# Side jobs of an MLP's up projection ordered and spaced differently, and low halves of its down projection made on GpSimd

### What does this kernel compute?

```python
def _mlp(h, w1, b1, w2, b2):
    return jnp.square(jax.nn.relu(h @ w1 + b1)) @ w2 + b2

# after the mixing sub-layer, for the latent stream xl (1, 2048, 1024):
hl2 = _modulate(xl, mod_l[3], mod_l[4])
xl = _layernorm(DEEPNORM_ALPHA * xl + mod_l[5] * _mlp(hl2, w_mlp1[l], b_mlp1[l], w_mlp2[l], b_mlp2[l]),
                ln_post_g[l, 1], ln_post_b[l, 1])
```

### Which lines change?

Four things change. (1) The jobs of the up stage: before, the rows came first, two in each u from 2 to 9 (at the products 1 and 5), then the mixings, one in each u from 10 on and two in u = 14. After, all mixings come first and then the rows, and the 36 jobs are spread evenly over the 28 steps u = 1 to 14 and 17 to 30, all at product 5; so eight of the steps have two jobs, one right after the other. (2) The low halves of the down stage's operands from the second block on (42 subtractions of 128x2048) are made by GpSimd and no longer by VectorE. (3) At the middle of the up stage (from u = 15 to 16) the operand splits come one product earlier, and at its end the splits of the first two down operands come behind those of the activations. (4) SyncE issues some stores and loads in another order around the two seams.

```diff
     def mix_in(q):
-        return (ld_cm[q % 2], 32 * (q // 2 + 1)) if q < 4 else (ld_cm[0], 64 + 32 + 16 * NTILE + 32 * (q - 3))
+        return (ld_cm[q % 2], 32 * (q // 2 + 1)) if q < 4 else (ld_cm[0], 32 * (q - 1))
...
-    SPLIT = 2
-    WORK = [("row", n) for n in range(NTILE)] + [("mix", q) for q in range(4, MIX)]
-    SLOTS = [(u, i) for u in range(SPLIT, SPLIT + NTILE // 2) for i in (1, 5)] + [(u, 5) for u in range(10, UH - 1)] + [(UH - 2, 1)] + [
-        (u, 5) for u in range(UH + 1, NU - 1)]
-    WORK_AT = dict(zip(sorted(SLOTS), WORK))
-
-    def steps(q):
-        return 4 * q + (2 * NTILE if q >= 4 else 0)
+    WORK = list(range(4, MIX + NTILE))
+    FREE = [u for u in range(1, NU - 1) if u not in (UH - 1, UH)]
+
+    def jobs(u):
+
+        n = FREE.index(u) if u in FREE else None
+        return [] if n is None else WORK[n * len(WORK) // len(FREE):(n + 1) * len(WORK) // len(FREE)]
...
     def split_op(r, i):
-        return op_s, 7 * r + i + 1
+        return (op_s[0], 7 * r + i + 1) if r < 3 else (op_s[1], 7 * (r - 3) + i + 1)
...
# load_a, SyncE
             if r == 0:
                 sp.wait_ge(st_left, LEFT0 + 16 * NTILE)
-                sp.wait_ge(*mix_out(MIX - 1))
                 for z in stored(UH):
                     sp.wait_ge(*z)
...
# the up stage, SyncE
-            if u == UH:
-                sp.wait_ge(up_s, up_at[u - 1, 6] + 1)
-                load_h(1, 6)
...
-            if u == NU - 1:
-                load_a(0)
-                load_a(1)
-                for i in range(2):
-                    sp.wait_ge(up_s, up_at[u, i] + 1)
-                    load_w2(0, i)
             if u:
                 store_mixed(u - 1)
+            if u == UH:
+                sp.wait_ge(up_s, up_at[u - 1, 6] + 1)
+                load_h(1, 6)
             if seam:
                 sp.wait_ge(up_s, up_at[u, 2] + 1)
                 load_h(1, 2)
             if u == NU - 1:
-                for i in (2, 3):
+                load_a(0)
+                load_a(1)
+                for i in range(4):
                     sp.wait_ge(up_s, up_at[u, i] + 1)
                     load_w2(0, i)
-                    load_a(i)
+                    if i in (1, 3):
+                        load_a(2 + i // 3)
...
# up_turn, VectorE (ScalarE's in the same way)
-            if p >= 4:
-                w, n = up_order[p - 4]
+            if (u, i) != (UH - 1, 0) and p - 3 >= 0:
+                w, n = up_order[p - 3]
                 if w == UH - 1:
                     low_op(1, n)
...
-            if (u, i) in WORK_AT:
-                kind, n = WORK_AT[u, i]
-                mix(n) if kind == "mix" else keep_left(n)
+            if i == 5:
+                for x in jobs(u):
+                    mix(x) if x < MIX else keep_left(x - MIX)
...
# down_turn, VectorE
-            if p >= 2:
-                w, n = down_order[p - 2]
-                if w + 1 < NV and fresh(w + 1):
-                    low_op(loaded(w + 1), n)
...
# the end of the up stage, VectorE (ScalarE's in the same way)
         for p in range(SEAM):
             up_turn(p)
             if p >= SEAM - LOOK2:
-                if p != SEAM - 2:
-                    low_op(2, (p + LOOK2 - SEAM) // 2)
                 low_a(p - (SEAM - LOOK2))
+        low_op(2, 0)
+        low_op(2, 1)
         down_turn(0)
...
# load_mix, GpSimd
             if q >= 2:
-                pool.wait_ge(*(mix_out(q - 2) if q < 4 else (st_left, LEFT0 + 16 * NTILE) if q == 4 else mix_out(q - 1)))
+                pool.wait_ge(*mix_out(q - 2 if q < 5 else q - 1))
...
# load_row, GpSimd
             if n == 0:
-                pool.wait_ge(*mix_out(2))
-                pool.wait_ge(z_s, NTILE)
-                for s in range(2):
-                    pool.wait_ge(st_hf[s], 16 * 4 * 4)
+                pool.wait_ge(*mix_out(MIX - 1))
...
# GpSimd, new
+        def low_op(r, i):
+            pool.wait_ge(op_hi, 7 * r + i + 1)
+            nc.gpsimd.tensor_tensor(opl[i][:], opf[i][:], oph[i][:].bitcast(F32), ALU.subtract).then_inc(op_s[1], 1)
...
# the down stage, GpSimd
         for v in range(1, NV):
+            if v + 1 < NV and fresh(v + 1):
+                for i in range(7):
+                    low_op(loaded(v + 1), i)
```

More of the change, by code:

```diff
@@ L742, in tail_programs @@
         "wo_scaled", "wo_hi", "wo_lo", "step", "y_hi", "y_lo", "wo_used", "proj", "z", "proj_read", "mv_done", "std", "rows"))
-    xT, evict, op_hi, op_s, mix_s = tx.sem("xT"), tx.sem("evicted"), tx.sem("op_hi"), tx.sem("op_lo"), tx.sem("mixed")
+    xT, evict, op_hi, op_s, mix_s = tx.sem("xT"), tx.sem("evicted"), tx.sem("op_hi"), (tx.sem("op_vector"), tx.sem("op_pool")), tx.sem("mixed")
     w_mix, w_hi, w_lo, up_s, snap, gat, relu_s, sq_s, pair_s = (tx.sem(n) for n in (
@@ L1080, in low_op @@
             dve.wait_ge(op_hi, 7 * r + i + 1)
-            nc.vector.tensor_tensor(opl[i][:], opf[i][:], oph[i][:].bitcast(F32), ALU.subtract).then_inc(op_s, 1)
+            nc.vector.tensor_tensor(opl[i][:], opf[i][:], oph[i][:].bitcast(F32), ALU.subtract).then_inc(op_s[0], 1)
         def mixed(u):
@@ L1141, in mix @@
             nc.vector.tensor_tensor(t[:, 0], b12, b11, ALU.subtract).then_inc(mix_s, 1)
-            dve.wait_ge(mix_s, steps(q) + 1)
+            dve.wait_ge(mix_s, 4 * q + 1)
             nc.vector.tensor_tensor(b12, b22, b12, ALU.subtract).then_inc(mix_s, 1)
             nc.vector.tensor_tensor(t[:, 1], b22, t[:, 0], ALU.subtract).then_inc(mix_s, 1)
-            dve.wait_ge(mix_s, steps(q) + 3)
+            dve.wait_ge(mix_s, 4 * q + 3)
             nc.vector.tensor_tensor(b21, b21, t[:, 1], ALU.subtract).then_inc(mix_s, 1)
         def keep_left(n):
-            dve.wait_ge(ld_cm[0], 64 + 32 + 16 * (n + 1))
+            dve.wait_ge(ld_cm[0], 32 * (MIX - 2) + 32 + 16 * (n + 1))
             nc.vector.tensor_tensor(cm[0][:, 0, :], cm[0][:, 0, :], cm[0][:, 1, :], ALU.mult).then_inc(mix_s, 1)
-            dve.wait_ge(mix_s, 16 + 2 * n + 1)
+            dve.wait_ge(mix_s, 4 * MIX + 2 * n + 1)
             nc.vector.tensor_tensor(cm[0][:, 0, :], cm[0][:, 0, :], ag[:], ALU.add).then_inc(mix_s, 1)
@@ L1426, in up_turn @@
                 high_op(0, 5 + p)
-            if p >= 4:
-                w, n = up_order[p - 4]
+            if p >= 3:
+                w, n = up_order[p - 3]
                 if w == UH - 1:
@@ L1445, in scalar @@
             if p >= SEAM - LOOK2:
-                if p != SEAM - 2:
-                    high_op(2, (p + LOOK2 - SEAM) // 2)
                 high_a(p - (SEAM - LOOK2))
+        high_op(2, 0)
+        high_op(2, 1)
         down_turn(0)
@@ L1613, in store_mix @@
             dst = d["h2t"][q // 4, :, :, q % 4] if q < 8 else d["w2t"][(q - 8) // 4, :, :, q % 4]
-            pool.wait_ge(mix_s, steps(q) + 3)
+            pool.wait_ge(mix_s, 4 * q + 3)
             pool.dma_start(dst[0:2].rearrange("o p n -> p o n"), t).then_inc(mix_out(q)[0], 16)
-            pool.wait_ge(mix_s, steps(q) + 4)
+            pool.wait_ge(mix_s, 4 * q + 4)
             pool.dma_start(dst[2:4].rearrange("o p n -> p o n"), cm[b][:].rearrange("p i n -> p (i n)")[:, 512:1536].rearrange("p (o n) -> p o n", o=2)
@@ L1648, in store_left @@
         def store_left(n):
-            pool.wait_ge(mix_s, 16 + 2 * n + 2)
+            pool.wait_ge(mix_s, 4 * MIX + 2 * n + 2)
             pool.dma_start(d["xn1"][n * P:(n + 1) * P, :], cm[0][:, 0, :]).then_inc(st_left, 16)
+        def low_op(r, i):
+            pool.wait_ge(op_hi, 7 * r + i + 1)
+            nc.gpsimd.tensor_tensor(opl[i][:], opf[i][:], oph[i][:].bitcast(F32), ALU.subtract).then_inc(op_s[1], 1)
         def load_left(f, t, h):
@@ L1689, in gpsimd @@
                 mix(3)
[L1690 to L1693, removed]
-            else:
-                load_row(n)
-                store_left(n)
+        for x in WORK:
+            if x < MIX:
+                load_mix(x)
+                store_mix(x)
+            else:
+                load_row(x - MIX)
+                store_left(x - MIX)
         for v in range(1, NV):
+            if v + 1 < NV and fresh(v + 1):
+                for i in range(7):
+                    low_op(loaded(v + 1), i)
             if v == 5:
```

### What does the profiler show before the change?

How to read it: one execution, slowest core, us unless ns; L and a number is a source line. 1 busy time by engine, 2 the same in 40 slices (tenths; PEclk the granted TensorE clock), 3 DMA queues, 4 the chain that set the end, 5 groups by cost and what they waited for, 6 DMA issues and landing times.

```text
span 3224.2 us, 35999 instructions
## 1 busy us (share of the span) xinstructions
PE 2957.7 (92%) x13816; PEld 2428.7 (75%) x13816; DVE 1853.1 (57%) x2496; ACT 1033.3 (32%) x1676; POOL 482.0 (15%) x628
## 2 busy tenths in 40 slices
PE   6999999999996889989999798897999799989994
PEld 3888888888884678868788576775888688878883
DVE  5831133112222878857766766665777666687667
ACT  2421000111112555542112444444555433313330
POOL 0423011010101222202202200010111000060003
PEclk9999999999999999989999898898999899999997
DMA  6732233333334545448847666776888755545552
GB/s 227 250 116 82 76 104 121 114 113 106 127 112 154 176 132 177 135 140 236 230 158 245 233 203 199 209 249 216 252 266 262 251 211 189 189 160 212 194 184 98
DMA packets 332912, 573.01 MB, mean 178 GB/s; under 512 B 23731, under 2 KB 212419, under 8 KB 326726
## 3 DMA queue, kind: packets, MB, share of 16 engines
q1 hardware_dynamic: 256646, 330.00, 32.1%
q0 software_dynamic: 58128, 200.85, 18.6%
q10 hardware_dynamic: 17968, 39.85, 3.7%
HBM read 371.37 MB, written 199.24 MB: 177 GB/s over the span
## 4 chain that ended last, share of the span: by engine, by line
PE 46%; DMA 9%; DVE 7%; issue 3%; ACT 2%; POOL 1%; SPq 0%; ACTq 0%; DVEq 0%; POOLq 0%
PE mix_bank L1562 5%; PE mix_bank L1563 5%; PE mix_bank L1564 5%; PE mix_bank L1524 4%; PE mix_bank L1525 4%; PE mix_bank L1526 4%; PE mix_bank L2328 3%; DMA tail_cm<-scratch_xn 3%; PE mix_bank L2267 2%; PE mix_bank L130 2%; PE mix_bank L132 2%; PE mix_bank L131 2%; DMA scratch_xn<-tail_cm 1%; PE mix_bank L1469 1%; PE mix_bank L1470 1%
## 5 line engine op out<-in xcount | busy, mean ns | idle before, releaser
L1524 PE MATMUL mix_bank<-tail_oph,tail_wh 128*128 128x512 f32 x896 | 363.7, 406 | 80.8 <-DVE tail_e L1113 46.2
L130 PE MATMUL head_bank<-head_hTh,head_wh 128*128 128x512 f32 x1024 | 400.9, 392 | 3.1 <-DVE head_hTl L547 2.3
L131 PE MATMUL head_bank<-head_hTl,head_wh 128*128 128x512 f32 x1024 | 398.6, 389 | 0.0
L132 PE MATMUL head_bank<-head_hTh,head_wl 128*128 128x512 f32 x1024 | 398.5, 389 | 0.0
L1562 PE MATMUL mix_bank<-tail_oph,tail_ah 128*128 128x512 f32 x896 | 353.9, 395 | 36.9 <-DVE tail_sum L1183 14.7
L1525 PE MATMUL mix_bank<-tail_opl,tail_wh 128*128 128x512 f32 x896 | 360.2, 402 | 0.0
L1526 PE MATMUL mix_bank<-tail_oph,tail_wl 128*128 128x512 f32 x896 | 359.8, 402 | 0.0
L555 DVE CAST head_wh<-head_raw 128x1024 fp32r<-128x1024 f32 x64 | 44.6, 697 | 543.5 <-PE head_bank L132 414.5
L1563 PE MATMUL mix_bank<-tail_opl,tail_ah 128*128 128x512 f32 x896 | 352.6, 393 | 0.0
L1564 PE MATMUL mix_bank<-tail_oph,tail_al 128*128 128x512 f32 x896 | 352.4, 393 | 0.0
L309 ACT ACTIVATE head_stage<-head_bank,all_b_in_col 128x512 f32<-128x512 f32 (+1 forms) x136 | 91.4, 677 | 590.8 <-PE head_bank L132 567.3
(11 more groups left out here) (274 smaller groups left out, 5477.6 us busy)
## 6 DMA issues: line engine op xcount, KB each, us to landing
tail_a<-scratch_a SPq DMA_DIRECT2D x112, 512.0 KB, 3.2
head_raw<-in_w_in SPq DMA_DIRECT2D x64, 512.0 KB, 4.1
scratch_proj<-head_stage POOLq DMA_DIRECT2D x128, 256.0 KB, 2.7
tail_raw<-in_w SPq DMA_DIRECT2D x64, 512.0 KB, 5.8
scratch_a<-tail_e SPq DMA_DIRECT2D x128, 256.0 KB, 6.3
tail_op<-scratch_w2t SPq DMA_DIRECT2D x28, 1024.0 KB, 5.7
scratch_a<-tail_sm SPq DMA_DIRECT2D x96, 256.0 KB, 8.8
tail_op<-in_w SPq DMA_DIRECT2D x21, 1024.0 KB, 5.7
```

What stands on the lines that cost most here:

```text
L130: nc.tensor.matmul(out, wh, xh, start=(k == 0), stop=False)
L131: nc.tensor.matmul(out, wh, xl, start=False, stop=False)
L132: last = nc.tensor.matmul(out, wl, xh, start=False, stop=(k == k_tiles - 1))
L1524: nc.tensor.matmul(out[:], wh[p % 7][:, k, :], oph[i][:, k, :], start=(k == 0 and i in (0, 1, 3)), stop=False, skip_group_check=True)
```

### How long did it take before?

| | before |
|---|---|
| median of 3 runs | 3222.89 us (3221.06 to 3226.03) |
| profiled execution, its own time | 3226.03 us |
| its span in the trace | 3224.2 us |
| TensorE busy | 2957.7 us (92%) |
| VectorE busy | 1853.1 us (57%) |
| ScalarE busy | 1033.3 us (32%) |
| GpSimd busy | 482.0 us (15%) |

### What was predicted before the run?

TensorE was taken to set the time, as long as in-order VectorE feeds it. The up stage wins 64 - 32 - 13 = 19 us, the down stage perhaps 2 us, giving 3202 us, range 3168 to 3240.

### Did it help?

The edit cost 1.6% of the run time.

| | before | after |
|---|---|---|
| median of the comparison | 3224.46 us (3221.06 to 3228.81) | 3274.05 us (3273.14 to 3278.31) |
| span of the profiled execution | 3224.2 us | 3273.0 us |
| last matmul of the up stage starts at | 2548.6 us | 2593.4 us |
| last matmul of the down stage starts at | 3191.3 us | 3237.7 us |
| VectorE busy | 1853.1 us | 1805.7 us |

The change makes the kernel slower: ratio 1.0155, 95% interval 1.0138 to 1.0173. Of the 48.8 us between the spans, 44.8 us are there when the up stage ends and 46.4 us when the down stage ends. So the down stage, where VectorE was relieved, gives nothing back and costs next to nothing; the loss is in the up stage.

A forecast was written before the change was run, and what follows sets the result against it.

The forecast's parts named there:

- TensorE sets the time as long as VectorE feeds it: Up stage before the change: VectorE waits for row loads, so eight u with two rows lose 53 us in all.
- the middle's approach: Up stage before the change: two mixing jobs close together before the middle cost some 11 us more.
- Nine rows need 116 us where seven steps give 133 us: Second half of the up stage: nine rows in seven u need about 116 us of 133 us, so they nearly hide.
- 5 us for stalls at double rows: Up stage after the change: 5 us lost where a step has two rows.
- Five products of lookahead (13.5 us) absorb a stand: First half of the up stage: five products of lookahead, 13.5 us, absorb some of the mixings' lost time once.
- Mixings first lose about 32 us in the first half: First fourteen u: seventeen mixing intervals take 292 us where thirteen u take 247; after lookahead about 32 us stay lost.
- 8 us at the end of the up stage for the second row of the last step: End of the up stage: a second row must go round before the first activation load, costing 8 us.
- GpSimd's low halves hide: Down stage: 5.7 us per low half against 5.42 us per product, wanted about six products after its buffer came free.
- a lighter VectorE may give back 2 us: Down stage: with 42 low halves moved to GpSimd, VectorE's lighter load may win 2 us.
- The strongest way to the other side: Low halves take 8 us or more, or mixings average 20 us, doubling the first half's loss; kernel ends near 3250 us.
- the prediction's own rule: First half: seventeen mixing intervals, 17.2 us each in the mean, against thirteen u of 247 us, less 13.5 us lookahead.

### Why was the prediction wrong?

The main cause of the measured slowdown (3224.46 to 3274.05 us, ratio 1.0155) is that eight steps of the up stage have two side jobs in one turn: VectorE ends the first, then stands still until that job's buffer has been stored and loaded again, and TensorE runs out of results that VectorE must add. With the new order and spread of the jobs alone the kernel took 3262.6 us, 35 us over before; with the same jobs in the same order but never two in one turn it took 3212.82 us, 50 us less. (That kernel also had two mixings fewer ahead of the middle of the stage, and yet the second half, which got them, became shorter.) The second cause is the reordering at the two seams, the middle and the end of the up stage, which alone took 3246.23 us, 19 us over before. GpSimd's share alone changed nothing (3227.39 against 3227.21 us).

The forecast sum was 21 us won. Below, a step is the time from the first matmul of its product 1 to that of the next, 19.04 us when undisturbed. Up to step 16 the forecast was 32 us won (64 lost before, 32 lost after); the trace has 3.7 us lost. In steps 17 to 30 it was 5 us lost; the trace has 26.2. In the last step it was 8 us lost; the trace has 15.0. Behind the up stage it was 2 us won; the trace has 4.0 lost, and what these come from stays open (with the new jobs alone they are 5.4). The largest misses are the first two, and they have one cause, the pairs.

Point by point:

- **TensorE sets the time as long as VectorE feeds it, and in the kernel before it loses time at the rows.** Right. Steps 1 to 14 took 325.1 us where fourteen undisturbed ones take 266.6, so 59 us were lost there (the prediction had 64 us with the middle's approach). The kernel that spaced the jobs better won 15.6 us over before. The 443 "products" in 100 us are matmuls; a product has 12 of them.
- **Nine rows need 116 us where seven steps give 133 us, so the rows now nearly hide; 5 us for stalls at double rows.** This step failed. Comparing sums of round trips with sums of steps is right only for jobs that are spread; two in one turn leave the second no time at all. Each pair of rows in the second half made VectorE stand 6.9 to 7.0 us and TensorE wait 6.5 us or so, and its step 8.5 to 9.0 us longer: 26 us in three pairs, where the kernel before, with single mixings, lost none in those steps. Placed one at a time the rows hid better, but not in full: with the pairs parted, step 21 still took 27.6 us, behind one stand of 7.2 us, and steps 22 to 30 together 175.4 us instead of 171.4.
- **Five products of lookahead (13.5 us) absorb a stand.** Failed. The lookahead is that of the weights' low halves. What comes late first is another thing in VectorE's queue, the addition of TensorE's result. In a plain step ScalarE's relu followed it within 0.6 us and the copy that frees TensorE's bank came 2.2 us after that. A pair of rows delays VectorE by 9.4 us (6.9 us of standing and 2.5 us for the second row) and made TensorE wait 6.5 us, so under 3 us were absorbed, not 13.5. Moving the jobs behind that addition did not help (19.3 us in three waits, against 19.4 us): the next addition then came late.
- **Mixings first lose about 32 us in the first half, against 64 us before.** The loss before was of that size, but the step failed for the same reason: it averaged eighteen mixings over fourteen steps, where in the trace the single ones cost nothing and the pairs nearly everything. VectorE stood 11.4, 12.6 and 10.2 us at three pairs of mixings, 34.2 us in all, and TensorE waited 34.5 us in three waits; at the fourth pair, just ahead of the middle, it was 15.5 us, for 17.4 us. Each stand was paid in full. Steps 1 to 14 became 15.2 us shorter, steps 15 and 16 became 18.9 us longer. With the new jobs alone 6.7 us were won up to step 16, and the seams' reordering, alone, lost 8.1 us there.
- **8 us at the end of the up stage for the second row of the last step.** Right in size: with the new jobs alone the last step took 7.0 us more. But TensorE's wait for the first activations stayed as it was (7.7 us, 7.9 before); what came on top was a wait of 4.7 us on the up stage's own matmuls, behind the last pair of rows.
- **The seams' reordering.** It was left out of the sum altogether, and cost 19 us by itself, of which the steps at the two seams show 15: 8 at the middle and 7 at the end, where TensorE waited 16.3 us for the first activations instead of 7.9. SyncE's order alone is 6 us of it by the medians (3234.14 against 3228.39 us); the rest came only with the moved splits, and why these cost that much stays open.
- **GpSimd's low halves hide, and a lighter VectorE may give back 2 us.** They hide. They took 4.78 us each against 5.7 us forecast and a pitch of 5.42 us, and with them alone on GpSimd TensorE started 2143 matmuls between 2600 and 3100 us against 2144. The 2 us did not show.
- **The strongest way to the other side: mixings that average 20 us or low halves of 8 us.** It named the wrong mechanisms, with 3250 us. The mixings cost more because they stood in pairs, not because one took longer. Its sum does not hold together either: at 20 us the mixings would lose 80 us by the prediction's own rule, two and a half times the 32 us and not twice, and twice would give 3234 us.

### What carries over to other kernels?

When side jobs go through one buffer on an engine that works in order, space them by their round trip, one at a time; parting eight pairs won 50 us here, though VectorE's stands added up to nearly the same, 79.7 us in 10 with the pairs and 76.6 us in 23 without. Keep pairs away from the middle and the end of a stage above all: there, parting one pair won 18 and one 9 us. Count by steps when two kernels are compared, as a fixed window of time catches the faster one in another step. To price a stand, do not take the prefetch depth: look in the timeline for the first thing behind the job that another engine waits for, and read its slack there (here under 3 us), and then the next one, because moving the job past the first only brings up the second. When a queue's order is changed, find the instruction with the latest wait that now stands ahead of an urgent load.

### What did the runs show of the hardware?

The cost of a wait goes on a little behind it. TensorE's timeline in the kernel after, at the first pair of rows (start us, us, what, and in brackets the wait), and then the stretches just before and just behind the wait (columns as in the earlier trace rows):

```profile
2344.17 0.76 PE L1515 MATMUL mix_bank<-tail_oph,tail_wh 128*128 128x512 f32 x1 [6.46 <-ACT tail_e L1357]
2344.73 0.63 PE L1516 MATMUL mix_bank<-tail_opl,tail_wh 128*128 128x512 f32 x1
2345.16 0.63 PE L1517 MATMUL mix_bank<-tail_oph,tail_wl 128*128 128x512 f32 x1
...
2349.00 0.44 PE L1517 MATMUL mix_bank<-tail_oph,tail_wl 128*128 128x512 f32 x1
2349.28 0.39 PE L1515 MATMUL mix_bank<-tail_oph,tail_wh 128*128 128x512 f32 x1
2349.50 0.39 PE L1516 MATMUL mix_bank<-tail_opl,tail_wh 128*128 128x512 f32 x1
```

```profile
2336.00:2337.00 1.00, 1.00 (x6) 0.84 (x5) 0.40 (x1) 0.00 (x0) 0.00 (x0) 1.00 0.01 4
2344.00:2347.00 3.00, 2.83 (x7) 2.28 (x8) 2.93 (x6) 0.54 (x2) 0.00 (x0) 0.50 0.74 243
```

Before the wait the granted clock was 1.00 (2.4 GHz) and a matmul started every 0.23 us; behind it the clock was 0.50 (1.2 GHz) and ten matmuls started 0.43 us apart, before the pitch was 0.23 us again. The twelve matmuls from 2344.17 to 2349.28 us took 5.1 us where 2.7 would do, so the 6.46 us wait cost 2.4 us more. Three such waits explain why three pairs of rows made the steps 26.2 us longer while the waits add up to 19.4 us.

VectorE's subtraction of 128x1024 rose from 1337 to 1791 ns in the mean when GpSimd subtracted beside it, while its median stayed (1225 and 1226 ns) and its longest went from 3307 to 4432 ns: a few are held up long, the others not at all. Its additions from PSUM kept their median of 686 ns. The Trainium skill, "SBUF — State Buffer", section "SBUF: two separate sides", says that VectorE with two SBUF inputs and a GpSimd operation that reads SBUF take one port pair as an exclusive lock, for a whole instruction; the trace agrees, as the subtraction has two SBUF inputs and the addition has one.

GpSimd's subtraction of 128x2048 took 4.78 us in the mean where VectorE's took 2.29 us. The Trainium skill, "GPSIMD Engine Reference", section "Performance versus the Vector engine", gives 4497 and 2293 ns for an addition of this size, 1.96 times as long; the ratio here is 2.09, measured with both engines at work.
